# Attention values in another order: mix the tokens first, multiply by the value weights afterwards

## The edit

The order of two products is swapped. Before, values for all 512 tokens are made from the input and the split value weights (32 heavy steps), then weighed by the probabilities. After, the split input is transposed to token-major (32 "x_turn" steps of four 128-column products with an identity), the transposed probabilities are split in two fp32r parts, sixteen "mix" steps (twelve 512-column products each) form the probability-weighted input of each head, and eight "ctx" units multiply that by the unsplit float32 value weights in 64-column stationary tiles. The list of slots is re-paced: other numbers of light units between the key quarters, eight between keys and mixing, the rest among the mixing steps and after them. The ring gets other late buffers.

```diff
-LIGHT_BETWEEN = (4, 6, 6, 6, 7, 7, 6, 6, 6, 5, 5, 4, 4) + (0, 0, 0, 2, 2, 2, 2, 4)
+LIGHT_BETWEEN = (4, 5, 5, 5, 5, 5, 5, 5, 5, 5, 5, 4, 0)
+LIGHT_AHEAD = 8
...
-    heavy = [s for h in range(1, HEADS) for s in row("k", h)] + values[0]
+    heavy = [s for h in range(1, HEADS) for s in row("k", h)]
...
-    slots += values[1][:12] + attn[0][:2] + values[1][12:]
-    slots += attn[1][:2] + attn[0][2:] + attn[1][2:]
+    slots += light[:LIGHT_AHEAD]
+    light, light_last = light[LIGHT_AHEAD:-2], light[-2:]
+    mix = [("mix", k) for k in range(KT)]
+    ctx = [[("ctx", half, p) for p in range(PAIRS)] for half in range(2)]
+    for k in range(0, MIX_HALF, 2):
+        slots += mix[k:k + 2] + light[:1]
+        light = light[1:]
+    for p in range(PAIRS):
+        slots += [mix[MIX_HALF + p], ctx[0][p]]
+    for k in range(MIX_HALF + PAIRS, KT):
+        slots += mix[k:k + 1] + light[:1]
+        light = light[1:]
+    slots += light + ctx[1] + light_last
+    slots += attn[0] + attn[1]
...
+    for k in range(KT):
+        u = KEY_HALF + 1 + k // 2 if k < MIX_HALF else KEY_END + 1 + (k - MIX_HALF) // 2
+        at(pe, u, ("x_turn", 2 * k), ("x_turn", 2 * k + 1))
+        at(act, u, ("x_hi", k))
+        at(dve, u, ("x_lo", k))
...
-    free += [(VALUE_END[0] + 4.0, V0, ("weighed", 0))]
-    free += [(VALUE_AT[1, 2 * i + 1] + 0.0, X0 + i, ("values", 2 * i + 1)) for i in range(X_RAWS)]
+    free += [(POOL_AT + 1.0, POOL0, ("pooled", 0))]
+    free += [(MIX_AT[4 * i + 3] + 0.0, X0 + i, ("mixed", 4 * i + 3)) for i in range(X_RAWS)]
+    free += [(CTX_AT[i // 2, PAIRS - 1] + 0.0, X0 + X_RAWS + i, ("ctx", i // 2)) for i in range(X_RAWS)]
...
+            def x_turn(i):
+                o = claim(("x_turn", i))
+                pe.wait_ge(ident_made, 1)
+                source = (all_hi, all_lo)[i % 2][i // 2]
                 for b in range(KB):
+                    mm = pe.matmul(o[:, P * b:P * b + P], source[:, P * b:P * b + P], ident_r[:], start=True, stop=True)
...
-            def value_step(slot):
...
+            def mix_step(k):
+                o = claim(("mix", k))
...
                 for b in range(KB):
                     hi, lo = all_hi[k][:, P * b:P * b + P], all_lo[k][:, P * b:P * b + P]
-                    pe.matmul(o, hi, wh, start=k == 0, stop=False)
-                    pe.matmul(o, lo, wh, start=False, stop=False)
-                    mm = pe.matmul(o, hi, wl, start=False, stop=k == KT - 1)
+                    pe.matmul(o, hi, prob_hi[:, b, :], start=b == 0, stop=False)
+                    pe.matmul(o, lo, prob_hi[:, b, :], start=False, stop=False)
+                    mm = pe.matmul(o, hi, prob_lo[:, b, :], start=False, stop=b == KB - 1)
+                mm.then_inc(used, 1)
+
+            def ctx_step(unit):
...
+                await_unit(pe, unit)
+                block_of = raw_of(unit)
+                for i in range(MIX_HALF):
+                    k = MIX_HALF * half + i
+                    for e in range(2):
+                        c = P * p + T * e
+                        mm = pe.matmul(o[T * e:T * e + T, 0:P], mixT[k][:, c:c + T],
+                                       block_of[:, 2 * P * i + P * e:2 * P * i + P * e + P],
+                                       start=k == 0, stop=k == KT - 1)
                 mm.then_inc(used, 1)
```

More of the change, by code:

```diff
@@ L45 @@
 QUARTERS = UNIT // S
-GROUPS_V = AW // S
+MIX_HALF = KT // 2
 C_G1 = 0
@@ L78, in stream @@
     slots = [s for pair in zip(row("ki", 0), row("k", 0)) for s in pair]
-    values = [[("vals", g, k // QUARTERS, k % QUARTERS) for k in range(KT)] for g in range(GROUPS_V)]
     light = []
@@ L106, in unit_of @@
 def unit_of(slot):
-    return slot if slot[0] == "cols" else slot[:3]
+    return slot[:3] if slot[0] == "rows" else slot
 def width_of(unit):
     return S // 2 if unit[:2] == ("rows", "ki") else S
-UNITS = list(dict.fromkeys(unit_of(s) for s in SLOTS))
+UNITS = list(dict.fromkeys(unit_of(s) for s in SLOTS if s[0] != "mix"))
 NU = len(UNITS)
@@ L121 @@
 ROW_END = {s[1:3]: n for n, s in enumerate(SLOTS) if s[0] == "rows"}
-VALUE_AT = {(s[1], QUARTERS * s[2] + s[3]): n for n, s in enumerate(SLOTS) if s[0] == "vals"}
-VALUE_END = [VALUE_AT[g, KT - 1] for g in range(GROUPS_V)]
-HEAVY = [n for n, s in enumerate(SLOTS) if s[0] != "cols"]
+KEY_END = ROW_END["k", HEADS - 1]
+KEY_HALF = SLOTS.index(("rows", "k", HEADS - 1, 1))
+MIX_AT = [n for n, s in enumerate(SLOTS) if s[0] == "mix"]
+CTX_AT = {s[1:]: n for n, s in enumerate(SLOTS) if s[0] == "ctx"}
+CTX_END = CTX_AT[1, PAIRS - 1]
+HEAVY = [n for n, s in enumerate(SLOTS) if s[0] == "rows"]
 PIECE_AT = {n: p for p, n in enumerate(HEAVY)}
@@ L235, in plan @@
             at(dve, u, ("take", g))
-    logits_at, turned_at, masked_at = [], [], []
+    logits_at, masked_at = [], []
     for p in range(PAIRS):
@@ L245, in plan @@
         at(dve, u, ("k_mean", p))
-        at(act, u + 1, ("k_root", p))
-        at(dve, u + 3, ("k_factor", p))
+        last = p == PAIRS - 1
+        at(act, u if last else u + 1, ("k_root", p))
+        at(dve, u + 1 if last else u + 3, ("k_factor", p))
         at(pe, logits_at[p], ("logits", p))
-        at(dve, max(u + 3, logits_at[p]), ("logit_scale", p))
-        u = max(u + 4, logits_at[p] + 1, picked + 2 * p)
+        at(dve, logits_at[p] if last else max(u + 3, logits_at[p]), ("logit_scale", p))
+        u = logits_at[p] + 1 if last else max(u + 4, logits_at[p] + 1, picked + 2 * p)
         at(dve, u, ("logit_mask", p))
-        at(act, u + 1, ("soft_exp", p))
-        at(dve, u + 2, ("soft_factor", p))
+        at(act, u if last else u + 1, ("soft_exp", p))
+        at(dve, u + 1 if last else u + 2, ("soft_factor", p))
         masked_at.append(u)
[L255 to L274, removed]
+        turn_at = max(u + 7, KEY_END + 1 + p) if p < PAIRS - 1 else KEY_END + 7
+        at(pe, turn_at, ("prob_turn", p))
+        at(act, turn_at, ("prob_hi", p))
+        at(dve, turn_at, ("prob_lo", p))
+    for k in range(KT):
[3 more added lines that the diff above has]
+        at(dve, u, ("x_lo", k))
+    at(act, q_turned + 1, ("ident", 0))
+    for k, u in enumerate(MIX_AT):
+        at(act if k % 2 == 0 else dve, u, ("mix_take", k))
+    at(dve, CTX_END, ("c_scale", 0))
+    at(pe, CTX_END + 1, ("c_turn", 0))
+    at(act, CTX_END + 1, ("c_copy", 0))
     u = LAST["ff1", NG - 1]
@@ L278, in plan @@
     at(dve, u + 3, ("x2_factor", 0))
-    return pe, act, dve, masked_at[-1], turned_at[-1]
-PE_AFTER, ACT_AFTER, DVE_AFTER, MASKED_AT, TURNED_AT = plan()
+    return pe, act, dve, masked_at[-1]
+PE_AFTER, ACT_AFTER, DVE_AFTER, MASKED_AT = plan()
+POOL_AT = min(n for n, steps in PE_AFTER.items() if ("pool_mm", 0) in steps)
 SMALL = {s: n for n, s in enumerate(s for u in range(-1, NS) for s in PE_AFTER.get(u, []))}
@@ L300, in psum_uses @@
             take(s[1:3], 5 if s[1] == "ki" else s[2] % 3, n)
-        elif n >= 0 and s[0] == "vals" and s[2:] == (0, 0):
-            for b in range(KB):
-                take(("v", s[1], b), b, n)
+        elif n >= 0 and s[0] == "mix":
+            take(s, s[1] % 2, n)
+        elif n >= 0 and s[:2] == ("ctx", 0):
+            take(("ctx", s[2]), (2, 3, 6, 7)[s[2]], n)
         elif n >= 0 and s[0] == "cols" and s[2] == 0:
@@ L309, in psum_uses @@
                 acc = 9 - acc
[L310 to L315, removed]
+        spare = (0, 1, 3, 6, 7) if n > CTX_END else (3, 6, 7)
         for step in PE_AFTER.get(n, []):
-            b = min(spare, key=lambda i: last[i])
+            b = 2 * (step[1] % 2) if step[0] == "x_turn" else min(spare, key=lambda i: last[i])
             take(step, b, n)
@@ L326 @@
          ("own", 0), ("cst", 0), ("side", 0)]
-WANTED = [min(n for n, s in enumerate(SLOTS) if unit_of(s) == u) - (0 if u[0] == "cols" else LEAD) for u in UNITS]
+WANTED = [min(n for n, s in enumerate(SLOTS) if unit_of(s) == u) - (LEAD if u[0] == "rows" else 0) for u in UNITS]
 LOADS += [("unit", u) for u in sorted(range(2, NU), key=lambda u: WANTED[u])]
 X_FROM = (0, 2, 4, 8, 12)
-RAWS, KEY_RAWS, MASK_RAWS, ROW_RAWS, OWN_RAWS, V_RAWS, X_RAWS = 9, 2, 1, 1, 1, 1, KT // 2
+RAWS, KEY_RAWS, MASK_RAWS, ROW_RAWS, OWN_RAWS, POOL_RAWS, X_RAWS = 9, 2, 1, 1, 1, 1, KT // 4
 KEY0 = RAWS
@@ L334 @@
 OWN0 = ROW0 + ROW_RAWS
-V0 = OWN0 + OWN_RAWS
-X0 = V0 + V_RAWS
+POOL0 = OWN0 + OWN_RAWS
+X0 = POOL0 + POOL_RAWS
 def ring():
@@ L354, in ring @@
         unit = UNITS[load[1]]
-        if unit[0] == "cols":
+        if unit[0] != "rows":
             free.append((float(SLOTS.index(unit)), b, load))
@@ L406, in build @@
         mT = at("mT", [P, KT, T], F32, B + 4 * KBY)
-        v_late = [at(f"v_late{i}", [P, S], F32, B + (8 + 2 * i) * KBY) for i in range(KB)]
+        prob_hi = at("prob_hi", [P, KB, S], F32R, B)
+        prob_lo = at("prob_lo", [P, KB, S], F32R, B + 8 * KBY)
         A = region(64)
-        all_hi = [at(f"all_hi{k}", [P, S], F32R, A + 4 * KBY * k) for k in range(KT)]
```

(128 more changed lines are left out.)

17 lines of the change are left out of this document (5 added, 12 removed).

## The computation

```python
h = _rmsnorm(x, norm1[l])
proj = jnp.einsum('bsd,de->bse', h, w_in[l])
(u_pool, c_b, c_c, c_x, q, k, v, qi, ki, wi, gate_logits) = jnp.split(proj, pts, axis=-1)
a = _multiscale_pool(u_pool, pool_w[l], pool_scale[l])
bconv = _short_conv(c_b, c_c, c_x, conv_w[l])
...
# inside the attention, for a block of tokens
logits = jnp.einsum('thd,tkhd->thk', qq, kg) * (HEAD_DIM ** -0.5)
p = jax.nn.softmax(jnp.where(valid[:, None, :], logits, -jnp.inf), axis=-1)
o = jnp.einsum('thk,tkhd->thd', p, vg)
...
merged = (g[:, :, 0] * (a @ w_pool_out[l]) + g[:, :, 1] * (bconv @ w_conv_out[l])
          + g[:, :, 2] * (c @ w_attn_out[l]))
x = x + merged @ w_o[l]
h2 = _rmsnorm(x, norm2[l])
x = x + jnp.square(jax.nn.relu(h2 @ w_ff1[l])) @ w_ff2[l]
```

## The kernel as it stood

| what | value |
|---|---|
| median of 3 runs | 818.63 us |
| profiled execution, its own time | 816.44 us |
| its span, slowest core (all 8: 810.3 to 814.6) | 814.6 us |
| TensorE busy | 681.9 us, 84% |
| VectorE busy / ScalarE busy | 148.6 us, 18% / 134.6 us, 17% |
| data moved, mean rate | 272.09 MB, 334 GB/s |
| chain that ended last: DMA / TensorE | 47% / 46% |
| granted TensorE clock | 9 tenths or more in every slice |

### Profiler output for the unedited kernel

One profiled execution on the slowest core, in us unless ns is written; L12 is line 12 of the kernel. 1 busy time (PEld: TensorE's weight loads), 2 busy tenths in 40 slices (PEclk: granted clock), 3 DMA queues, 4 the chain that ended last, 5 costly groups with the idle time before them and its releaser, 6 DMA issues.

```text
span 814.6 us, 7180 instructions; the slowest of 8 cores (810.3 to 814.6 us)
## 1 busy us (share of the span) xinstructions
PE 681.9 (84%) x3086; PEld 301.6 (37%) x3086; DVE 148.6 (18%) x246; ACT 134.6 (17%) x214; POOL 10.6 (1%) x20
## 2 busy tenths in 40 slices
PE   8999999889999999999999996666666666666665
PEld 4655444433355485568633331111111111111111
DVE  4672488110311241112011000000000000000000
ACT  4672323310312322122100000000000000000000
POOL 0000000000220000000000000000000000000000
PEclk9999999999999999999999999999999999999999
DMA  8999999999999999999999999999999999999995
GB/s 253 339 345 337 335 344 345 347 330 343 343 318 339 346 344 345 331 315 344 345 342 332 344 344 345 341 334 346 340 349 335 344 342 346 334 348 341 343 340 186
DMA packets 38766, 272.09 MB, mean 334 GB/s; under 512 B 4432, under 2 KB 4688, under 8 KB 6224
## 3 DMA queue, kind: packets, MB, share of 16 engines
q1 hardware_dynamic: 38736, 271.65, 97.8%
HBM read 271.11 MB, written 0.52 MB: 333 GB/s over the span
## 4 chain that ended last, share of the span: by engine, by line
DMA 47%; PE 46%; DVE 4%; SPq 1%; ACT 1%; issue 1%; DVEq 0%; ACTq 0%
DMA raw<-w 47%; PE banks L792 23%; PE banks L836 4%; PE banks L837 4%; PE banks L838 4%; PE banks L823 2%; PE banks L825 2%; PE banks L824 2%; PE banks L798 1%; PE banks L785 1%; DVE xc L1096 1%; PE banks L682 1%; PE banks L705 0%; PE banks L731 0%; SPq L583 0%
## 5 line engine op out<-in xcount | busy, mean ns | idle before, releaser
L792 PE MATMUL banks<-raw,f_st 128*64 128x512 f32 x512 | 125.5, 612 | 72.5 <-DMA raw<-w 70.4
L792 PE MATMUL banks<-raw,h2T 128*64 128x512 f32 x512 | 119.8, 601 | 42.0 <-DMA raw<-w 36.3
L792 PE MATMUL banks<-raw,own 128*64 128x512 f32 x576 | 133.6, 599 | 6.6 <-DMA raw<-w 5.8
L792 PEld LDWEIGHTS banks<-raw,f_st 128*64 128x64 f32 x512 | 31.5, 137 | 165.1 <-DMA raw<-w 124.3
L792 PEld LDWEIGHTS banks<-raw,h2T 128*64 128x64 f32 x512 | 33.3, 136 | 122.9 <-DMA raw<-w 64.9
L1113 DVE TENSOR_TENSOR w_lo<-raw,w_hi 128x512 fp32r<-128x512 f32 x68 | 47.2, 709 | 138.8 <-ACT w_hi L899 138.1
L792 PEld LDWEIGHTS banks<-raw,own 128*64 128x64 f32 x576 | 38.5, 136 | 84.5 <-issue 72.9
L899 ACT ACTIVATE w_hi<-raw 128x512 fp32r<-128x512 f32 x68 | 41.1, 626 | 77.8 <-PE banks L838 57.2
L823 PE MATMUL banks<-all_hi,w_hi 128*128 128x512 f32 x128 | 51.9, 406 | 1.6 <-DVE w_lo L1113 1.6
L836 PE MATMUL banks<-w_hi,all_hi 128*128 128x512 f32 x128 | 50.8, 397 | 0.0
L824 PE MATMUL banks<-all_lo,w_hi 128*128 128x512 f32 x128 | 50.0, 391 | 0.0
(11 more groups left out here) (185 smaller groups left out, 409.6 us busy)
## 6 DMA issues: line engine op xcount, KB each, us to landing
raw<-w SPq DMA_DIRECT2D x251, 1024.0 KB, 25.3
xc<-xT SPq DMA_DIRECT2D x3, 1024.0 KB, 16.6
xc<-xT SPq DMA_DIRECT2D x2, 512.0 KB, 7.2
raw<-w SPq DMA_DIRECT2D x1, 768.0 KB, 14.0
own<-xoT SPq DMA_DIRECT2D x1, 640.0 KB, 19.8
x_res<-xres SPq DMA_DIRECT2D x1, 512.0 KB, 15.8
out<-y SPq DMA_DIRECT2D x2, 256.0 KB, 16.1
raw<-w SPq DMA_DIRECT2D x1, 384.0 KB, 9.4
```

The source lines that it names most:

```text
L792: mm = pe.matmul(acc[T * half:T * half + T, :], stationary(name, k), block_of[:, GC * s + S * half:GC * s + S * half + S], start=k == 0, s ...
```

## Timing with the edit

The kernel now needs 4.5% more time.

The changed kernel is slower: 855.6 us median of 4 runs (850.7 to 860.29). Against the kernel before on the same chip the ratio is 1.045 (95% interval 1.0402 to 1.0497); measured once more beside it, 858.9 against 819.0 us, it was 1.048 (1.0457 to 1.0503). The forecast was 824 us, at most 837.

A forecast was written before the change was run, and what follows sets the result against it. Weight traffic was taken to set the end, with TensorE's net saving of about 16 us worth nothing there; 5 to 8 us of idle transfers, added to the kernel before, gave 824 us, range 815 to 837.

The forecast's parts named there:

- What bounds the kernel: Whole kernel: weight traffic sets the end, bytes stay the same, TensorE's net saving of about 16 us is worth nothing there.
- The prices of TensorE's steps: Values replaced: 91 us of value steps go; mixing brings back 45 us, context units some 14, turns at most 19.
- The mechanism of the loss: Key stage: fewer light units draw less, transfers run ahead until nine buffers are full, and idle transfers are not given back.
- The key stage: Light units fall from 72 to 58: TensorE 25 us shorter, 43 us less traffic drawn, transfers gain 24 to 27 us.
- The stretch behind the keys: From the last key product to the first mixing step: the forecast gave no term for idle transfers here.
- The term for idle transfers: Over the key stage: 5 to 8 us of idle transfers that nothing gives back, less if the pace matches better.
- The strongest counter-case: Key and mixing stages: turns and slower mixing leave nine buffers full, 20 us of gaps, 838 us; slower by over 2%: 0.15.

The follow-up runs named there:

- both edits: Changed kernel with the last sixteen turns moved behind the first eight mixing steps and 66 light units between the key quarters, not 58: 833.4 us, 1.0173 to the kernel before.
- late turns alone: Changed kernel with only the last sixteen turns moved behind the first eight mixing steps, 58 light units kept: 850.1 us against 828.9 for the kernel before, 1.026.

## Afterwards

### Why the prediction was wrong

**What bounds the kernel: right.** The forecast said that weight traffic sets the end, that the bytes stay the same and that TensorE's saving is worth nothing at the end. The bytes are 272.09 and 272.11 MB, TensorE ran out of work at 430 us in place of 469, and the kernel was not faster for it: 855.6 us in place of 818.6.

**The prices of TensorE's steps: right.** A turn of four blocks was put at most at 0.59 us; two in a row took 1.20. A context unit was put at 1.74 us and took 1.90, and two mixing steps, put at 5.66 us, took 5.7 (307.35 to 313.06 us).

**The mechanism of the loss: right in kind.** The forecast said that with fewer light units between the keys the transfers run ahead until the nine buffers are full, and that idle transfers are not given back. Up to its last key product (264 us) the changed kernel moved 86.1 MB, 82.1 units of 1.049 MB, and had used 72.1 units' worth (58 light, 8.5 of keys, 5.6 of input and constants). The transfers stood 10 units ahead, with nine buffers and a tenth that the pooling had freed: full. The kernel before stood 5.7 ahead there.

**The key stage: one count wrong, with little effect.** The forecast took 14 light units fewer over the key stage, 72 against 58. The 72 include four behind the last key product of the kernel before; up to that product there are 10 fewer, and by the forecast's own prices that makes 0 to 3 us of idle transfers in place of 5 to 8. Some executions grant single cores a lower clock; on the cores that kept a mean of 0.975 or more, the changed kernel has 3.9 us more idle time than the kernel before between 200 and 265 us (5.4 against 1.5), and the kernel before with nothing but the new numbers of light units lost 3.3 us (819.5 against 816.2).

**The stretch behind the keys: left out, and this is the step that failed.** The term for idle transfers, 5 to 8 us, ended at the last key; it measured 29 us (37.1 against 7.9). The sum priced the first sixteen turns, but put the stretch between the last key product and the first mixing step at nothing, and that stretch holds the other sixteen turns, four transposes of probabilities, the last softmax and eight light units. It took 43 us, where the kernel before has 9 us with four light units. With the buffers full, each transfer had to wait for a light step, and only four of these ended before 301 us, which let go 12 us of traffic in 37 us. **That is the main cause: from 264 to 307 us the transfers were in use 37% of the time, 27 us idle**, in a kernel whose span grew by 34 us.

The stretch was long for two reasons. Turns, transposes and light units are work for TensorE in any case; and TensorE stood still for 9 of the 43 us (34 busy), since ScalarE and VectorE empty the turns' banks in program order between the links of the softmax. With the last sixteen turns moved behind the mixing steps and eight more light units between the keys, the stretch took 22 us at 97%, and the kernel 833.4 us in place of 858.9 (the kernel before: 819.0); on the cores that kept their clock that is 828.9 in place of 847.4. There the change costs 32 us (847.4 against 815.2); the turns moved alone gave back 12 of them, the light units alone 11, and in each of these kernels the added idle time of the transfers is within 2.2 us of the added span. So the loss is neither the pace nor the turns alone, but a ring already full meeting a stretch that draws little.

**The rest.** 5 us of the 34 are packet time for the same bytes (802 against 797 us); what caused it stays open. The 14 us that remain with both edits are a hole in the mixing, 0.17 of 78 us: two mixing steps and their turns draw one unit. In the changed kernel the mixing, without these turns and behind a stretch that had left buffers to fill, kept the transfers 99% in use. Whether the mixing would cost something even without the moved turns stays open: the hole was read from the windows, and no run removed it.

**The strongest counter-case** of the forecast was that turns and slower mixing leave the nine buffers full through both stages, with 20 us of gaps and 838 us; it gave 15% to any time slower by over 2%. That turns meet full buffers is what happened, at 29 us; that mixing does was not so in the changed kernel, where the transfers were 99% in use over it.

The Trainium skill, Perfetto Trace Analysis, section "Optimization Strategy", says that consistent bubbles, the same gap repeating on the engine that should be saturated, can mean too little room for the next tile. The trace agrees: from 264 to 307 us the queue waited 44.0 us, in six waits, all for light steps that free a buffer.

### What to carry to other kernels

When a stream of weights bounds the end, price every stretch of the program by two numbers, its time and the traffic it draws, and add up the difference against the buffers that are free there. Here that is 37 us against four transfers, 12 us of traffic, with no buffer free. On-chip work that replaces streamed work draws nothing, so it needs room or light work beside it, all the more right behind a stage that ends with full buffers. Steps whose results are copied out by engines that are deep in another chain belong where those engines are free.

### What the runs showed of the hardware

The granted TensorE clock differed by chip, by die and by core, and moved the same kernel more than the change did: the kernel before took 819.0, 828.9 and 865.0 us on three chips. With the changed kernel's numbers of light units it was granted 0.81 on all four cores of one die from 300 to 375 us, in which TensorE never stood still; that is neither of the two levels of 1.2 and 2.4 GHz. The Trainium skill, TensorE: Matmul & The Clock Gate, section "Seeing it yourself", names a third state beside those two, 13/16 of the clock, to which a current limiter takes a whole die. The traces agree in the figure, since 13/16 is 0.8125, but not always in the extent: in the changed kernel on another chip, two cores of a die were granted 0.81 from 400 to 500 us while the other two had 1.00 and 0.97 (cores 0, 1, 2 and 3; the granted clock is the third number from the end, behind it the share of the DMA engines in use and GB/s).

```profile
400.00:500.00 100.00, 94.78 (x362) 28.80 (x358) 6.64 (x12) 5.72 (x11) 0.00 (x0) 0.81 1.00 339
400.00:500.00 100.00, 95.26 (x372) 29.61 (x368) 6.65 (x12) 5.72 (x11) 0.00 (x0) 0.81 1.00 339
400.00:500.00 100.00, 78.01 (x350) 23.69 (x346) 5.52 (x8) 5.12 (x10) 0.00 (x0) 1.00 1.00 339
400.00:500.00 100.00, 80.89 (x350) 24.51 (x348) 5.52 (x8) 5.12 (x10) 0.00 (x0) 0.97 0.99 340
```

In the changed kernel the clock also fell behind a wait: 0.74 on average from 275 to 300 us, so that part of it was at 1.2 GHz. TensorE had waited 3.44 us for a copy of a turn just before, as the timeline of the changed kernel shows (columns: start us, us, engine, line, operation; in brackets the idle time before it and what ended it):

```profile
277.10 0.93 PEld L743 LDWEIGHTS banks<-ident_r,all_hi 128*128 128x128 f32 x4 [3.44 <-ACT all_hi L1057]
...
279.00 3.68 PE L806 MATMUL banks<-raw,aT 128*64 128x512 f32 x8
```

The light unit behind it took 3.61 us in the chain in place of 1.87. Another at 290 us took 3.19, so that two units alone lost 3.1 us in the stretch where the buffers were waited for. With the turns moved away the clock in that stretch was 1.00 (late turns alone) and 0.93 (both edits).
